# SwiGLU gates of an encoder layer on eight cores: silu in one ScalarE activation in place of tanh and a VectorE sum and product

## The edit

The gate is formed by one activation, silu of the PSUM pair, written to o_th. VectorE's operation of G is gone; its product of U waits for the activation by a_r, the semaphore that also tells TensorE that the gate's pair is free. The factor 0.5 that was missing from (1 + tanh(g / 2)) * g is no longer made up for in the down product's scale, which goes from 0.25 to 0.5.

```diff
@@ counted_order
-            if k in ("G", "U", "D", "X", "Y", "KA", "OP"):
+            if k in ("U", "D", "X", "Y", "KA", "OP"):
                 vr += 1
                 rel[g - 1] = ("v", vr)
...
         if k == "G":
-            it["th"] = th
+            g_ar = ar
...
         elif k == "U":
+            it["g_ar"] = g_ar
@@ act
-                    e.activation(out=A32(o_th, [[1, SUP]]), in_=PS(b, [[1, SUP]]), func=AF.Tanh, scale=0.5).then_inc(a_th, 1)
+                    e.activation(out=A32(o_th, [[1, SUP]]), in_=PS(b, [[1, SUP]]), func=AF.Silu).then_inc(a_r, 1)
@@ dve
-                if k == "G":
-                    b = 2 * (it["g"] % 2)
-                    e.wait_ge(a_th, it["th"] + 1)
-                    e.scalar_tensor_tensor(out=fl(o_th), in0=fl(o_th), scalar=1.0, in1=PS(b, [[1, SUP]]), op0=ALU.add, op1=ALU.mult).then_inc(v_r, 1)
-                elif k == "U":
+                if k == "U":
                     b = 2 * (it["g"] % 2)
                     e.wait_ge(p_g, it["g"] + 1)
-                    e.wait_ge(v_r, it["vr"] - 1)
+                    e.wait_ge(a_r, it["g_ar"])
...
-                    e.scalar_tensor_tensor(out=xa, in0=PS(b, [[1, SUP]]), scalar=0.25, in1=xa, op0=ALU.mult, op1=ALU.add).then_inc(v_r, 1)
+                    e.scalar_tensor_tensor(out=xa, in0=PS(b, [[1, SUP]]), scalar=0.5, in1=xa, op0=ALU.mult, op1=ALU.add).then_inc(v_r, 1)
```

More of the change, by code:

```diff
@@ L416, in counted_order @@
     items, uses, att = merged_order()
-    g = vr = ar = th = hs = 0
+    g = vr = ar = hs = g_ar = 0
     nsq = nac = nnz = nh = nf = nos = 0
@@ L461, in counted_order @@
         if k == "G":
-            it["th"] = th
+            g_ar = ar
             it["th_w"] = act_vr.get("last", 0)
             it["kn_w"] = 16 * kn_n
-            th += 1
             if it["f"] == 0:
@@ L849, in build_program @@
         s_x1 = sem("x1st"); s_x2 = sem("x2st"); s_xs = sem("xs"); s_cl = sem("cl"); s_wv = sem("wv"); s_wvc = sem("wvc"); s_wvb = sem("wvb")
-        p_g = sem("pg"); v_r = sem("vr"); a_r = sem("ar"); a_th = sem("ath")
+        p_g = sem("pg"); v_r = sem("vr"); a_r = sem("ar");
         a_sq = sem("asq"); v_ac = sem("qac"); v_hl = sem("vhl"); a_rs = sem("ars"); v_h = sem("vh"); v_f = sem("vf")
```

## The program it belongs to

```python
def swiglu(h, w_gate, w_up, w_down):
    return (jax.nn.silu(h @ w_gate) * (h @ w_up)) @ w_down

x = x + 0.5 * swiglu(rms_norm(x, norm_ffn1), w_gate1, w_up1, w_down1)
x = x + mixer(rms_norm(x, norm_mix), w_in, a_sink, w_out, cos, sin)   # windowed and dilated attention
x = x + 0.5 * swiglu(rms_norm(x, norm_ffn2), w_gate2, w_up2, w_down2)
return rms_norm(x, norm_final)
```

## Where the time went without the edit

| what | us |
|---|---|
| median of 3 runs | 3077.2 (3071.97 to 3079.86) |
| profiled execution, its own time | 3071.25 |
| its span, slowest core (0) | 3069.4; the others 3040.3 to 3068.1 |
| TensorE busy | 2792.0 (91%) |
| VectorE busy | 1782.2 (58%) |
| ScalarE busy | 893.6 (29%) |
| gate and up groups and projections, matmuls (L905) | 1603.4 |
| VectorE, product of U (L1138), 198 times | 240.8 |
| VectorE, mask of a step (L1263), 288 times | 210.6 |
| ScalarE, two copies of a strided unit's result (L1107, L1108), 32 times | 1.09 and 1.15 each |
| mean granted clock of TensorE, by core | 0.975 to 0.981 |

### One profiled run, no edit

How to read it: one execution, slowest core, us unless ns; L and a number is a source line. 1 busy time by engine, 2 the same in 40 slices (tenths; PEclk the granted TensorE clock), 3 DMA queues, 4 the chain that set the end, 5 groups by cost and what they waited for, 6 DMA issues and landing times.

```text
span 3069.4 us, 47192 instructions; the slowest of 8 cores (3040.3 to 3069.4 us)
## 1 busy us (share of the span) xinstructions
PE 2792.0 (91%) x16002; PEld 1275.5 (42%) x16308; DVE 1782.2 (58%) x1963; ACT 893.6 (29%) x902; POOL 479.2 (16%) x624
## 2 busy tenths in 40 slices
PE   5988988989899999999889999799999998999996
PEld 2433433434344444444344444344444443444443
DVE  4654533644456655556577677654675768644534
ACT  2220302321132312544223242355432334122111
POOL 0000013000310014322341110223211011000000
PEclk9999999989999999999999999899999999999998
DMA  9887576464455446666564545367476543643522
GB/s 221 194 208 164 177 174 175 123 152 154 117 149 178 128 140 181 180 192 185 161 201 145 179 128 168 117 201 236 135 222 196 157 144 114 213 156 116 175 78 83
DMA packets 195322, 500.20 MB, mean 163 GB/s; under 512 B 34100, under 2 KB 60468, under 8 KB 193524
## 3 DMA queue, kind: packets, MB, share of 16 engines
q1 hardware_dynamic: 143972, 366.34, 36.3%
q0 software_dynamic: 51120, 130.83, 19.5%
HBM read 415.78 MB, written 143.07 MB: 182 GB/s over the span
## 4 chain that ended last, share of the span: by engine, by line
PE 68%; DMA 11%; DVE 7%; issue 6%; ACT 4%; SPq 2%; POOL 1%; DVEq 0%; ACTq 0%; POOLq 0%; another core or an unknown queue 0%
PE ps L905 37%; PE ps L916 20%; PE ps L940 4%; PE ps L976 3%; PE ps L1011 2%; DMA big<-x 2%; DMA kns<-big 2%; DMA big<-c_gu 2%; DVE big L1159 1%; ACT big L1067 1%; DMA kbs<-big 1%; DMA big<-cats 1%; DVE big L1124 1%; DMA vs<-big 1%; POOL big L1338 1%
## 5 line engine op out<-in xcount | busy, mean ns | idle before, releaser
L905 PE MATMUL ps<-big 128*128 128x512 bf16 x7052 | 1603.4, 383 | 110.8 <-ACT big L1083 30.4
L905 PEld LDWEIGHTS ps<-big 128*128 128x128 bf16 x7240 | 697.1, 99 | 963.1 <-issue 166.6
L916 PE MATMUL ps<-big 128*128 128x512 bf16 x3086 | 693.6, 381 | 15.5 <-DVE big L1145 8.5
L1124 DVE SCALAR_TENSOR_TENSOR big<-big,ps 128x1024 f32<-128x1024 f32 x198 | 241.3, 1218 | 471.4 <-ACT big L1067 470.8
L916 PEld LDWEIGHTS ps<-big 128*128 128x128 bf16 x3168 | 304.6, 98 | 383.1 <-issue 27.2
L1096 ACT ACTIVATE big<-ps 128x1024 bf16<-128x1024 f32 x288 | 296.5, 1030 | 523.4 <-PE ps L976 523.0
L1067 ACT ACTIVATE big<-ps 128x1024 f32<-128x1024 f32 x198 | 202.8, 1024 | 683.5 <-PE ps L905 676.7
L1145 DVE SCALAR_TENSOR_TENSOR big<-ps,big 128x1024 f32<-128x1024 f32 x144 | 176.1, 1223 | 296.3 <-PE ps L916 289.7
L1263 DVE TENSOR_TENSOR big<-big 128x1024 bf16<-128x1024 bf16 x288 | 210.6, 732 | 203.2 <-ACT big L1096 203.0
L1138 DVE TENSOR_TENSOR big<-big,ps 128x1024 bf16<-128x1024 f32 x198 | 240.8, 1216 | 77.7 <-PE ps L905 74.6
L1282 DVE RECIPROCAL big<-big 128x128 f32<-128x128 f32 x256 | 234.0, 935 | 6.6
(11 more groups left out here) (75 smaller groups left out, 1531.8 us busy)
## 6 DMA issues: line engine op xcount, KB each, us to landing
big<-c_gu SPq DMA_DIRECT2D x176, 512.0 KB, 4.2
big<-c_d SPq DMA_DIRECT2D x128, 352.0 KB, 3.7
big<-x SPq DMA_DIRECT2D x40, 512.0 KB, 5.0
big<-x SPq DMA_DIRECT2D x8, 2048.0 KB, 15.6
x1s<-big SPq DMA_DIRECT2D x32, 512.0 KB, 7.1
big<-vs POOLq DMA_DIRECT2D x32, 512.0 KB, 7.9
big<-c_wout SPq DMA_DIRECT2D x32, 512.0 KB, 8.1
big<-x1s SPq DMA_DIRECT2D x8, 2048.0 KB, 11.2
```

What stands on the lines that cost most here:

```text
L905: ins = e.matmul(out=PS(b + t, [[1, TT]]), lhsT=A16(wo + dc * 256, [[1, P]]), rhs=A16(oh + (dc * SUP + t * TT) * 2, [[1, TT]]), start=(dc ...
L916: ins = e.matmul(out=PS(b + t, [[1, TT]]), lhsT=A16(o_w[it["slot"]] + q * 256, [[1, P]]), rhs=A16(o_act + (q * SUP + t * TT) * 2, [[1, TT] ...
L1124: e.scalar_tensor_tensor(out=fl(o_th), in0=fl(o_th), scalar=1.0, in1=PS(b, [[1, SUP]]), op0=ALU.add, op1=ALU.mult).then_inc(v_r, 1)
```

## On the chip

Slower: a run takes 1.9% more time than it did.

The changed kernel takes 3137.1 us (3133.9 to 3138.9), the kernel before 3078.5 us beside it: a ratio of 1.0194, 95% interval 1.0173 to 1.0215. It is 1.9% slower, some 60 us; forecast were 3112 us, in a range of 3055 to 3170.

What follows compares the result with a forecast made beforehand. TensorE was taken to bound the kernel wherever the gates are formed. Table switches costing 65 us, less 30 us credited for VectorE's removed work, made a net 35 us slower, so 3112 us, range 3055 to 3170.

Steps and rivals of the forecast that it cites:

- silu is in another table than the exp: On ScalarE: silu expected in a table without exp, whereas tanh shares one with the attention's exp.
- Where it hurts: Eleven half-sweeps of 11 gates with attention steps between them: some 100 gates would each cost two loads of 1.28 us.
- How it gets onto TensorE's path: After a gate: load, silu, load, exp, 4.6 us (before 2.05); TensorE's next score step comes after about 4.45 us.
- The number of loads: On ScalarE: 200 more table loads, 257 us, in the place of 241 us of VectorE.
- The price of the switches: Stalls of TensorE's score steps waiting for the exp: 80 us, of which 65 taken, some falling into existing waits.
- those behind a square: About 35 gates with a 1.05 us square between silu and exp: stall grows by 1 us, 35 us more.
- The gain from VectorE: VectorE's sum-and-product at the gates removed, 241 us; TensorE waited 19.9 us for it; 30 us credited with smaller waits.

## Afterwards

### Why the prediction was right in its direction and short in its sum

**The main cause.** The change costs some 60 us because silu and the attention's exp lie in different tables and ScalarE does both in turn: 209 table loads of 1.28 us in place of 51. With tanh alone written where silu was (so that the gates are not the reference's) and everything else left as changed, the loads were back at 51 and the kernel took 3060.1 us, a ratio of 0.9942 to the kernel before, against 1.0194 with silu. So the switches cost 2.5%, 78 us, and the rest of the change gains 18 us. The same holds from the other side: the kernel before with only switches put in (208 loads, by a silu of one element behind each tanh beside the attention) was 3.2% slower.

**That silu is in another table than the exp** was forecast, and it is so: each of the 93 exps that come next after a silu has a load before it, where none had one.

**Where it hurts** was forecast as the half-sweeps with attention steps between the gates. Silu only there made the kernel 75 us slower than before, silu only in the seven others made it 14 us faster.

**How it gets onto TensorE's path** was forecast as the chain load, silu, load, exp (4.6 us) against the next scores some 4.45 us later, and longer where a square or the two copies of an attention result stand between. That is the way it goes: with load, silu, square, load and exp from 1832.17 to 1837.76 us the scores waited 0.85 us. With the two copies in the chain (L1067 silu, L1107 and L1108 the copies, L1096 the exp, L976 the scores):

```profile
1230.87 1.28 ACT L1067 ACT_TABLE_LOAD   x1 [4.21 <-PE ps L905]
...
1232.16 1.02 ACT L1067 ACTIVATE big<-ps 128x1024 f32<-128x1024 f32 x1
1233.08 1.07 ACT L1107 COPY big<-ps 128x512 f32<-128x512 f32 x1
...
1233.93 1.14 ACT L1108 COPY big<-ps 128x512 f32<-128x512 f32 x1
...
1235.09 1.28 ACT L1096 ACT_TABLE_LOAD   x1
...
1236.38 1.02 ACT L1096 ACTIVATE big<-ps 128x1024 bf16<-128x1024 f32 x1
...
1237.55 0.64 PE L976 MATMUL ps<-big 64*128 64x128 bf16 x8 [0.70 <-ACT big L1096]
```

TensorE's waits for the exp went from 33.4 us (13 times) before to 75.2 us (42 times) on the same core.

**The number of loads** was put at 200 more; it was 158: 93 more before exps and 79 more before gates (103, not 24), where 100 each were forecast, and 14 fewer before logarithms (11, not 25), of which the forecast said nothing.

**The price of the switches** is the first step that missed. The forecast added up 80 us of stalls at the exp and took 65, as some were to fall into waits that exist anyway; the switches cost 78 us, but not in that way. The stalls were put too high, those behind a square above all. Of the 93 exps with a load only 35 kept TensorE waiting, 47.6 us in all (core 5 of the changed kernel; the other 7 of the 42 waits stand at exps without a load). By what stood in the chain from gate to exp (the 0.2 us that each of some 80 gates was to stall are shared out in the forecast's column):

| in the chain | forecast | the trace |
|---|---|---|
| neither a square nor the two copies | 30 gates, 6 us | 53 exps, 9 waits, 14.4 us (10.2 of them in three) |
| a square, without the two copies | 35 gates, 42 us | 25 exps, 12 waits, 12.9 us |
| the two copies | 15 gates, 33 us | 15 exps, 14 waits, 20.3 us |

Against the kernel with tanh alone the waits for the exp grew by 39 us (36.1 to 75.2), not 65 or 80. What brings the loss to 78 us was not in the sum: TensorE's other waits grew by 15 us (its idle time by 54 us in all, 237.7 to 291.6), 9 of them waits for VectorE's product of U (5.3 to 14.4), and the other 25 us are busy time. The same 16308 matmuls took 2844.6 us, not 2819.4, at a mean granted clock of 0.966 and not 0.973 on these two cores. That the forecast 65 us lie so near 78 is in part luck: a term that was too large stood where a missing one belonged. Core 5 of before and after, in the same stretch of attention (us; TensorE busy, its loads, VectorE, ScalarE, GpSimd, granted clock, DMA share, GB/s), shows the waits and the lower clock together. Before:

```profile
1220.00:1250.00 30.00, 30.00 (x217) 13.71 (x215) 23.18 (x27) 16.99 (x18) 8.93 (x14) 1.00 0.62 176
1250.00:1280.00 30.00, 29.89 (x239) 14.10 (x239) 17.03 (x21) 18.35 (x20) 11.02 (x17) 1.00 0.62 160
```

After:

```profile
1220.00:1250.00 30.00, 25.19 (x168) 10.96 (x165) 10.47 (x12) 19.10 (x20) 9.09 (x13) 0.89 0.44 128
1250.00:1280.00 30.00, 25.33 (x184) 11.44 (x180) 12.67 (x17) 17.86 (x18) 8.47 (x12) 0.94 0.62 179
```

TensorE is idle for 9 us of 60, and its granted clock is 0.89 and 0.94 where it was 1.00. One spot of it in the changed kernel's timeline (L1011 is the product of the masked exps with the values, L905 the matmuls and weight loads of two gate or up groups):

```profile
1222.38 1.28 ACT L1096 ACT_TABLE_LOAD   x1
1222.62 0.41 PE L1011 MATMUL ps<-big 128*64 128x128 bf16 x8 [1.05 <-ACT big L1108]
...
1224.85 0.64 PE L976 MATMUL ps<-big 64*128 64x128 bf16 x8 [1.60 <-ACT big L1096]
...
1225.42 5.31 PE L905 MATMUL ps<-big 128*128 128x512 bf16 x16
...
1227.03 0.15 PEld L905 LDWEIGHTS ps<-big 128*128 128x128 bf16 x1 [0.27 <-issue]
...
1227.46 0.15 PEld L905 LDWEIGHTS ps<-big 128*128 128x128 bf16 x1 [0.28 <-issue]
...
1231.79 3.14 PEld L905 LDWEIGHTS ps<-big 128*128 128x128 bf16 x16 [0.22 <-issue]
1231.80 3.63 PE L905 MATMUL ps<-big 128*128 128x512 bf16 x16
```

After waits of 1.05 and 1.60 us the next 16 matmuls took 5.31 us; for some 3 us of it their weight loads come 0.43 us apart, where the next group has 16 of them in 3.14 us and took 3.63 us. The granted clock was 0.50 from 1226.40 to 1229.50 us and 1.00 in the next group, from 1231.80 to 1235.43 us. Over the two stretches above it was 1.00 where TensorE was busy for 59.9 us of 60, and 0.89 and 0.94 where it was busy for 50.5. That the 25 us are all of this kind was read from the traces, not tested by a run that changes the clock alone, and the size differs by core: in the mean of the six cores of each kernel whose matmuls are all recorded it is 19 us.

**The gain from VectorE** is the second step that missed: 30 us were credited, 18 us measured with tanh alone (ratio 0.9942, 0.9919 to 0.9965). VectorE shed 241 us, of which TensorE had waited for 19.9 us, and the longest of those waits (9.3 us, in the first half-sweeps) did not go away but passed to ScalarE: TensorE's waits for the gate's own activation hold one of 8.6 us after the change. With silu only in the seven half-sweeps without attention 14 of the 18 us were there; the 4 us left for the attention stages are within the intervals of the two ratios.

Sum: 18 us gained and 78 lost, 60 us slower, in the place of 30 gained and 65 lost, 35 us slower.

### What to carry to other kernels

Before one activation function is exchanged for another, ask which function runs on ScalarE before and after it, in time and not in the source: here 158 more loads of 1.28 us, 203 us of an engine that was idle for 71% of the span before the change, still cost 78 us of the whole, above all because 35 of the 93 exps with a load before them came too late for the matmuls that wait for them. A busy share says nothing on that; the number of loads, the chain from gate to exp, and the time until TensorE comes back for it do. Where a function suits only part of the kernel, give it to that part: silu in the seven half-sweeps without exps, tanh in the others, was 14 us faster than before (ratio 0.9956, 0.9938 to 0.9975), and the scale of the down product can go with the half-sweep.

### What the runs showed of the hardware

At one place waits of TensorE went with a loss beyond their own length: after two of 1.05 and 1.60 us a group of 16 matmuls took 5.31 us instead of 3.63, with a granted clock of 0.50 over 3.1 us of it. Not every wait was like this: after the one of 0.85 us the clock was 1.00 (1838 to 1845 us). And 25 of the 79 us between the slowest cores of the kernels with silu and with tanh alone are longer matmuls at a clock of 0.966 instead of 0.973 (19 us in the mean of six cores). No run here changes the clock alone.

A function came from more than one table here. With the change the loads before the logarithm fell from 25 to 11, while those before the exp rose from 0 to 93: the 14 logarithms that no longer had one stand behind an exp whose table had been loaded for it after a silu, so that load brought a table which the logarithm uses too. And tanh, which shares a table with exp in the kernel before (no load before any of 288 exps), shares one with silu in the kernel with the switches alone (43 small silus right behind a tanh without a load). None of the tables used serves silu and exp: 93 times an exp was next after a silu, each time with a load.
